# Four one-element activations ahead of ScalarE's function changes, in a two-layer encoder step

## The diff under test

A helper runs an activation of one element with a given function; nothing reads its result, and it waits for nothing but its turn on ScalarE. It is called at four places: with Sqrt ahead of the last head's square, with Sqrt ahead of the squares of layer 1's input norm, with Exp after that norm's last scaling, and with Sqrt ahead of the squares of the final norm.

```diff
-        epsT = new("epsT", [P, 1])
+        epsT, unread = new("epsT", [P, 1]), new("unread", [P, 1])
...
+            def table_for(func):
+
+                nc.scalar.activation(unread[0:1, 0:1], epsT[0:1, 0:1], func)
...
+            table_for(ACT.Sqrt)
             so_square(A_H - 1)
             so_roots()
             weights_to(UO0 + 4)
...
+            table_for(ACT.Sqrt)
             for k in range(KT):
                 square(1, k)
                 identity(xhi[:, k, :], H[:, k, :], scale=col(P_NA1 + k)).then_inc(S("xn_hi"), 1)
             norm_root(1)
             for k in range(KT):
                 identity(xq[:, k, :], H[:, k, bass.ds(own, N1)], scale=col(P_NA1 + k)).then_inc(S("xq"), 1)
+            table_for(ACT.Exp)
...
             ffn(1)
 
+            table_for(ACT.Sqrt)
             for m in range(KT):
                 act.wait_ge(S("y_add"), m + 1)
                 nc.scalar.activation(sqb[:, m, 0:N1 - 2], H1[:, m, 2:N1], ACT.Square).then_inc(S("f_sq"), 1)
```

## The program it belongs to

```python
def rmsnorm(x, g):
    xf = x.astype(jnp.float32)
    y = xf * lax.rsqrt(jnp.mean(xf * xf, axis=-1, keepdims=True) + EPS)
    return (y * g.astype(jnp.float32)).astype(x.dtype)

# layer 0: hn = rmsnorm(h, norm_attn[0]); differential attention, head by head:
p = jax.nn.softmax(s, axis=-1)                        # Exp
a = p[:, :, 0] - lam * p[:, :, 1]
a = rmsnorm(a, subln) * (1.0 - lam_init)              # "head norms": Square, Sqrt
out = jnp.concatenate([a, pooled], axis=-1) @ w_out
# every layer: h = h + conv_ffn(rmsnorm(h, norm_ffn[i]))
(jax.nn.silu(gate) * val) @ w_down                    # Silu
# layer 1: hn = rmsnorm(h, norm_attn[1]); sliding-window attention with a sink:
p = jax.nn.softmax(jnp.concatenate([s, sk], axis=-1), axis=-1)[..., :-1]   # Exp
# at the end
y_prompt = rmsnorm(hp, norm_final)                    # Square, Sqrt
```

## The kernel as it stood

| | us |
|---|---|
| time, median of 3 | 771.63 |
| profiled execution, its own time | 772.43 |
| its span, slowest core (core 1) | 770.9 |
| spans of the 8 cores | 763.7 to 770.9 |
| TensorE busy | 695.9 (90%) |
| VectorE busy | 475.2 (62%) |
| ScalarE busy | 365.1 (47%) |
| ScalarE's 8 table loads | 1.28 each |

### Its profile

How to read it: one execution, slowest core, us unless ns; L and a number is a source line. 1 busy time by engine, 2 the same in 40 slices (tenths; PEclk the granted TensorE clock), 3 DMA queues, 4 the chain that set the end, 5 groups by cost and what they waited for, 6 DMA issues and landing times.

```text
span 770.9 us, 14476 instructions; the slowest of 8 cores (763.7 to 770.9 us)
## 1 busy us (share of the span) xinstructions
PE 695.9 (90%) x4687; PEld 652.3 (85%) x4687; DVE 475.2 (62%) x968; ACT 365.1 (47%) x782; POOL 137.1 (18%) x159
## 2 busy tenths in 40 slices
PE   3899999757789999989999999999659899999995
PEld 3888879645678899989999999989647799999995
DVE  3781215777862768778888888894686315444444
ACT  5755118456663646343454444547865324222222
POOL 2367207488100010100000000000444300000000
PEclk9999999888889999999999999999957789999999
DMA  8932324131311545334454444439710058888800
GB/s 257 243 109 84 80 96 117 30 77 28 107 56 48 162 145 152 122 106 141 145 156 165 137 141 133 135 119 334 244 51 3 1 185 256 281 281 271 288 26 35
DMA packets 29210, 106.92 MB, mean 139 GB/s; under 512 B 3616, under 2 KB 4080, under 8 KB 28624
## 3 DMA queue, kind: packets, MB, share of 16 engines
q1 hardware_dynamic: 27296, 99.16, 41.1%
q0 software_dynamic: 1840, 6.84, 3.4%
HBM read 101.65 MB, written 2.49 MB: 135 GB/s over the span
## 4 chain that ended last, share of the span: by engine, by line
PE 61%; DVE 16%; issue 9%; ACT 6%; POOL 5%; DMA 1%; DVEq 0%; ACTq 0%; SPq 0%; POOLq 0%
PE PS L1374 24%; PE PS L1395 13%; PE PS L1452 6%; DVE wlo L940 5%; PE PS L1676 5%; DVE conv L943 4%; PE PS L1758 2%; PE PS L1568 2%; DMA wraw<-w 1%; POOL wsum L414 1%; ACT whi L601 1%; POOL pooled L414 1%; PE PS L1618 1%; DVE v1T L940 1%; PE PS L1493 1%
## 5 line engine op out<-in xcount | busy, mean ns | idle before, releaser
L940 DVE TENSOR_TENSOR wlo<-wraw,whi 128x1024 fp32r<-128x1024 f32 x90 | 111.4, 1249 | 41.4 <-ACT whi L601 41.4
L1374 PE MATMUL PS<-xhi,whi 128*128 128x322 f32 x368 | 116.2, 316 | 0.0
L1374 PE MATMUL PS<-xhi,wlo 128*128 128x322 f32 x368 | 114.5, 311 | 0.0
L1374 PE MATMUL PS<-xlo,whi 128*128 128x322 f32 x368 | 114.3, 311 | 0.0
L601 ACT CAST whi<-wraw 128x1024 fp32r<-128x1024 f32 x92 | 94.1, 1044 | 23.5 <-PEq L1457 10.7
L1395 PE MATMUL PS<-x,wbig 128*128 128x140 f32 x704 | 87.5, 283 | 0.0
L1395 PEld LDWEIGHTS PS<-x,wbig 128*128 128x128 f32 x704 | 85.4, 190 | 0.0
L1374 PEld LDWEIGHTS PS<-xlo,whi 128*128 128x128 f32 x368 | 69.8, 190 | 0.3
L1374 PEld LDWEIGHTS PS<-xhi,wlo 128*128 128x128 f32 x368 | 69.7, 189 | 0.0
L1374 PEld LDWEIGHTS PS<-xhi,whi 128*128 128x128 f32 x368 | 69.3, 188 | 0.3
L940 DVE TENSOR_TENSOR resid<-PS,resid 128x320 f32<-128x320 f32 (+3 forms) x112 | 48.2, 457 | 33.5 <-PE PS L1395 20.7
(11 more groups left out here) (231 smaller groups left out, 1509.5 us busy)
## 6 DMA issues: line engine op xcount, KB each, us to landing
wraw<-w SPq DMA_DIRECT2D x92, 512.0 KB, 4.0
wbig<-w SPq DMA_DIRECT2D x82, 512.0 KB, 5.5
xraw<-xt SPq DMA_DIRECT2D x3, 1024.0 KB, 14.9
whi<-whi SPq DMA_DIRECT2D x6, 256.0 KB, 3.5
resid<-xf POOLq DMA_DIRECT2D x1, 1288.0 KB, 10.6
xraw<-xt SPq DMA_DIRECT2D x2, 512.0 KB, 7.7
out_v<-values POOLq DMA_DIRECT2D x1, 768.0 KB, 8.0
invc<-invc POOLq DMA_DIRECT2D x1, 644.0 KB, 5.1
```

What stands on the lines that cost most here:

```text
L940: return nc.vector.tensor_tensor(dst, a, b, op)
L1374: last = nc.tensor.matmul(dst, w, x, start=start and i == 0, stop=stop and i == 2, skip_group_check=check)
```

## Expected

TensorE's waits for ScalarE were taken as the bound, so a load counts only where last waited for. Gains of 0.9 + 0 + 1.2 + 1.3 = 3.4 us (0.44%) gave 768.2 us, range 766.0 to 770.4.

## On the chip

New time over old: 0.9918, so faster.

Over the executions that are compared, the kernel after takes 0.9918 of the time of the kernel before, 95% interval 0.9905 to 0.9932: some 6.3 us less than the 770.7 us of the kernel before (median of 7 executions), with a range from 5.2 to 7.3 us. The times of the kernel after are 763.65, 763.99 and 765.44 us; in four more executions, as in some of the experiments and of the kernel before, the cores of one die showed a lower granted clock than those of the other, and these are left out.

A forecast was written before the change was run, and what follows sets the result against it.

The forecast's parts named there:

- The forecast's price of the loads: All four places: gains of 0.9 + 0 + 1.2 + 1.3 = 3.4 us, 0.44%, from moving four loads of 1.28 us.
- what it had as zero: Layer 1's input norm: gain 0; the feed-forward chains in between: should only shift, no term in the sum.
- Which loads count: At the four places, a table load counts only where it is the last thing TensorE waits for.
- the input norm's: Layer 1's input norm: root 1.28 us earlier, but ScalarE then waits longer for TensorE's key and value units; gain 0.
- Head norms: Before the head norms' root: load moved ahead of the last head's square, nearly wholly hidden; gain 0.8 to 1.1, taken 0.9 us.
- Exponentials: Layer 1's exponentials: load at 562.66 is on the chain with TensorE waiting behind it; gain 1.2 of 1.28 us.
- Final norm: Final norm: load at 762.77 is on the chain with nothing beside it; ScalarE's 3.15 us idle has room; gain 1.28 us.
- should only shift: Layer 0's and layer 1's feed-forward, between the changed places: a TensorE chain expected only to shift, with no gain counted.
- The clock as the way to the other side: Granted clock, slowest core: another 0.011 lost would cost 6.6 us against 3.4 won, ending about 775 us; no separate chance given.

## Afterwards

### Why the prediction was wrong

The kernel became about 6.3 us faster, 0.82% (0.68 to 0.95%), where 3.4 us (0.44%) and a time no lower than 766.0 us were forecast. The forecast's price of the loads stands, 3.7 us for 3.4; what it had as zero does not.

- **Which loads count.** The prediction moved four loads of 1.28 us and let three of them count, all but the input norm's. That holds. With the input norm's load alone put back to its root, the time from the root of layer 0's feed-forward norm to layer 1's first exponential was 281.32 us against 281.35, and the ratio to the kernel before 0.9914 against 0.9918.
- **Head norms, 0.9 us forecast.** Measured 1.1: from the first exponential to the feed-forward norm's root the fastest cores took 122.0 us before and 120.9 after. The load does delay the last head's square, as forecast, but TensorE has part of the output projection to do until then.
- **Exponentials, 1.2 us forecast.** From the input norm's root to layer 1's first exponential it took 34.37 us before and 33.07 us with all but the input norm's activation, where a load still stands ahead of that root as it did before: 1.3.
- **Final norm, 1.28 us forecast.** The last stretch went from 126.21 to 124.93 us, and with that activation alone to 124.94.
- **"In between, layer 0's feed-forward and layer 1's are a TensorE chain that should only shift."** This is the step that failed. The shift itself changed the speed. Before, TensorE idled 2.0 us in layer 0's feed-forward on every core, and shortly after its clock fell to 1.2 GHz for some 3.2 us; after the change it idles as long and the clock stays at 2.4 GHz, on every core. With the head norms' activation alone the low clock was gone (248.29 us from the root of layer 0's feed-forward norm to that of layer 1's input norm, 249.81 before), with the three others it was there (248.53, against 246.99 with all four), and with the load early but 1.3 us of idle activations put ahead of the root it was back on seven of eight cores. The low clock costs 1.54 us. On every core it went by when the idle comes: 116.2 us or more after the clock's last rise it fell, up to 115.9 us it didn't, or with a later last rise 99.4 and 98.7. The Trainium skill says of this, in "TensorE: Matmul & The Clock Gate", section "Part 1: The HAM clock gate (the "warmup" mystery)", that the chip judges the engine's activity on a rhythm of its own that doesn't restart with the kernel, so that a change of clock depends on where the work lands in it. The trace agrees in this, with these numbers, that the same idle costs the clock or not by its place in time; when that rhythm starts isn't shown by these runs.
- **The clock as the way to the other side.** The prediction did name the granted clock as what could outweigh 3.4 us, but as a loss and as a property of a core. It was a gain, at one place. The idle and the slow matmuls behind it stand in the trace of the kernel before and could have been read ahead; that a shift of one microsecond would do away with them only the runs showed.

The main cause of the outcome is thus two things, by the stages of the profiled executions: the loads that left the path, 1.1 + 1.3 + 1.3 = 3.7 us, and the low clock that layer 0's feed-forward lost with the earlier start, 1.5 us; together 5.2. About 1.1 us of the 6.3 stay without a cause that was shown, with an uncertainty of about as much. Of the 2.9 us by which the gain exceeds the forecast, 1.5 are thus the clock, 0.3 the loads, and 1.1 open. The mean span of all eight cores, which doesn't hang on the slowest one, was 765.9 us in 21 executions of the kernel before and 760.2 us in three of the kernel after, 5.7 us less with a standard error of 0.8; on the average what is left, 0.5 us, lies within the error.

In the averages by stage the rest lies in the clock in layer 0's attention, which took 1.1 us less than the load explains though most of it lies ahead of the first changed instruction (before, two of the eight cores had the low clock there for 24 us and six for 14; after, all eight for 14), and in layer 1's attention, 0.75 us less, with 0.6 us more at the start. Both attentions also differ from core to core where nothing was changed: with the final norm's activation alone, layer 1's took 71.1 us on three cores and 73.8 to 74.0 on five. But layer 1's attention is not chance alone. With the head norms' activation alone the mean span fell by 5.9 us (766.2 to 760.3, four executions), as much as with all four, though the load and the low clock account for 2.6 of it; in its profile that stage took 69.2 us on average, against 74.5 before and 73.7 with all four, and its clock was low for 27 or 38 us in place of 44 to 58. So a chain that "should only shift" changed its speed there too, and what the other three activations won in their own stages, 2.6 us, was lost again in this one. No run isolated its start in time as the reason.

### What to carry to other kernels

A table load that stands at the end of a wait is worth its 1.28 us only if the engine it delays is the last one waited for; put it where ScalarE waits for another engine anyway, and check who that engine waits for. Where TensorE idles some two microseconds inside a long run of matmuls, look for slow matmuls just behind the idle: here a shift of 1.1 us upstream won another 1.5 us there, so a "pure shift" needs a look at the granted clock too. For gains of under 1%, compare stage by stage on all cores, and the mean span of all cores over several executions, and not only the time of the slowest.

### What the runs showed of the hardware

A switch of table cost 1.28 us and no more: the load at 237.78 us is followed by its activation at 239.08 and the next at 239.19. The Trainium skill, "ScalarE: Activation LUTs", section "What ACT_TABLE_LOAD costs", has 1283 ns for the load, which agrees, and 1380 ns of drain with it, 2.66 us in all; in this trace no drain is seen beside the load, and the gains of 1.3 us for each of the two loads taken off the path whole go with the measurement.

An idle of TensorE of 2.0 us, after some 80 us of matmuls with no gap above 0.2 us, was followed by 1.2 GHz in the kernel before and not in the kernel after. And layer 1's attention, with the same instructions, took between 67.4 and 79.6 us on the cores of these runs, longer where its clock stayed low longer: the fastest cores had it low for 27 us of the stage and its approach, the slowest for 61. In one execution with a further delay of 0.67 us put ahead of the head norms' root, seven cores took 68.2 us there; with the whole change as it stands it was 72.0 to 74.8.
